# A two-branch decoder layer on eight cores: ScalarE's function tables loaded by hand instead of by the compiler

## The chip, the cores and the metric

The kernel runs on all 8 NeuronCores of one Trainium2 chip (two dies of four cores), each with TensorE (matrix products), VectorE, ScalarE, GpSimd and SyncE (which starts most DMAs). The cores don't talk to each other during the run. The metric is the time of one launch in microseconds, that of the slowest core.

## The reference

One decoder layer for a prompt of 1024 tokens and 8 single sample tokens, model width 1024. Two token mixers read the same normalised input: an RWKV-7 recurrence (16 heads of 64) and gated linear attention, GLA (4 heads with keys of 128 and values of 256). Their outputs are merged, and a SwiGLU feed-forward follows.

```python
xn = rmsnorm(h, norm_mix)
proj = xn @ w_in
# RWKV-7: w_log = -softplus(-(w0 + tanh(w_lo) @ w2)) - 0.5 ; decay = exp(-exp(w_log)) ; a = sigmoid(a0 + a_lo @ a2)
#   kk = kk / max(sqrt(sum(kk * kk)), 1e-12) ; S = S*decay - (S kk)(kk a) + v k ; o = S r ; group norm of o
# GLA: log_a = log_sigmoid(g_lo @ gla_a2 + gla_ab) / 16 ; chunked exp(cumsum(log_a)) ; rms norm of o
merged = sigmoid(gate_a) * rwkv_out + sigmoid(gate_b) * gla_out
h = h + merged @ w_o
h = h + (silu(gate) * up) @ ffn_w_down      # gate, up = rmsnorm(h, norm_ffn) @ ffn_w_gu
y = rmsnorm(h, norm_final)
```

What matters here is which functions ScalarE evaluates. Every inverse root is `exp(-0.5 * ln(x))`; every sigmoid is a tanh of half the argument; log_sigmoid is made of abs, exp and ln; the feed-forward uses silu.

## The kernel before

The program is written engine by engine, with semaphores between the engines; the order of each engine's instructions is the order in which its function writes them. ScalarE's function `_(act)` (from line 1008) is the one concerned. Its helper `f` (L1010) issues an activation, so nearly all of ScalarE's rows carry L1010. Its stages, which every core runs for its own last 128 prompt tokens and one sample (but with all tokens ahead of them in the recurrences):

- **First norm.** Squares of eight tiles of x (TensorE sums them), two casts of low-rank weights, then for three column blocks Ln (`N_RS`), and Exp. VectorE (L1298, L1295) makes the normalised input from it, and TensorE's first projections wait for that.
- **Four GLA heads** (`for h in range(GH)`). Abs, Exp, Ln give the decay; the copies of the sample's and the tokens' values (L1077, L1080) let TensorE go on with its value tiles; four Exps give the chunk decays; copies of keys (L1089), casts of the next head's weights (L1017), two Tanh of the output gate (`TGB`, which also empty bank 2 for the next gate product), a copy of the output (`OG`, L1099) and of the sample's key (`GKS`, L1101), which TensorE and VectorE (L1366) pass on to one another at the end of the head, the Square, and the Ln and Exp of the output norm.
- **Eight RWKV head pairs.** `first_phase(i, s)` is pair i's front part, cut into slots s that are laid beside the 16 steps of pair i-1's state chain (TensorE's four 64x64 products, then VectorE's L1426, one after the other). In it ScalarE has Tanh of decay (`LD`) and rate (`A`), Exp of the summed decay (`EP`, `B`), `A + 1`, `T0R` (a scaled copy of the receptance out of bank 6, for VectorE's L1392 and L1394), the Square of the keys, Ln and Exp of their length (`EM`), and the token-shift copies `mix`. VectorE takes L1392 and L1394 in the same queue in which its chain steps L1426 stand. `second_phase(i)` then has TensorE's gram products, a relay of 16x16 blocks through DRAM, VectorE's block inverses, and on ScalarE copies of transposes, the norm of pair i-1 (`norm_square`, `norm_root`: Ln and Exp), two copies `RH`, the Tanh of the gate `TG`, and the copies `U`.
- **The end.** The norm of pair 7, the output projection, the FFN norm (`inverse_rms(0)`: Ln, Exp), 22 Silu, the down projection, the last norm (`inverse_rms(1)`).

Of the kernel before, what the change touches and what calls it, by code (L numbers as in the profile page):

```python
# [15 lines left out]
ACT = mybir.ActivationFunctionType  # L16
ALU = mybir.AluOpType
AX = mybir.AxisListType

CORES = 8  # L20
P = 128
# [134 lines left out]
def hybrid_step(nc, xT, xo, gains, consts, w_lo, w_glo, mu_lo, w_gla, w_gla2, glapar, w_pair, par,  # L156
                gla_s, wkv_s, w_o, w_gu, w_d, yT, shT, wkvp, glap, wkvs, glas):
    with ExitStack() as ctx:
# [847 lines left out]

        @block.scalar
        def _(act):
            def f(out, in_, func, bias=0.0, scale=1.0):
                return nc.scalar.activation(out, in_, func, bias=bias, scale=scale)  # L1010

# [13 lines left out]
            def pair_high(i, part):  # L1025
# [6 lines left out]
                else:  # L1032
                    weight_high((part, i), WVH, src, D, pw[part], 16, g_vps, GH * (NG + 1))

            for kt in range(KT):
                act.wait_ge(x_loaded[kt], 16)
                if kt >= 2:
                    act.wait_ge(sq_used, kt - 1)
                f(N_SQ[kt % 2], XR[:, kt, 0:TS], ACT.Square).then_inc(sq_ready, 1)
# [9 lines left out]
            for kt in range(KT):  # L1049
                act.wait_ge(xn_ready, kt + 1)  # L1050
                nc.scalar.copy(XH[:, kt, :], XR[:, kt, :]).then_inc(x_hi, 1)

            for b, (c0, n) in enumerate(XB):
                act.wait_ge(done[b], JOB[b, "lo"])
                f(N_T0[:, 1 + c0:1 + c0 + n], bank[b][:, 0:n], ACT.Copy, scale=MULO[:, 0:1]).then_inc(mu_ready, 1)
# [6 lines left out]
            gla_high(0)  # L1062

            for h in range(GH):
                if h:
                    act.wait_ge(g_scan, h)
                else:
                    act.wait_ge(g_free, 1)
                for b, (c0, n) in enumerate(TB):
                    act.wait_ge(done[b], JOB[b, ("g decay", h)])  # L1070
                    f(E0[:, c0:c0 + n], bank[b][:, 0:n], ACT.Abs, GPAR[:, h:h + 1]).then_inc(g_abs, 1)
                act.wait_ge(g_abs, h * 3 + 3)
                f(E0, E0, ACT.Exp, scale=-1.0).then_inc(g_en, 1)
                act.wait_ge(g_en, h + 1)
                f(E0, E0, ACT.Ln, bias=1.0).then_inc(g_ln, 1)
                act.wait_ge(g_vps, h * (NG + 1) + 1)
                nc.scalar.copy(VSM[0:1, :], bank[3][0:1, 0:DV]).then_inc(g_v, 1)  # L1077
                for tt in range(NG):
                    act.wait_ge(g_vps, h * (NG + 1) + tt + 2)
                    nc.scalar.copy(VTM[:, tt, :], bank[4 - tt % 2][:, 0:DV]).then_inc(g_v, 1)  # L1080
                    if tt == 1:
                        act.wait_ge(g_scan, h + 1)
                        f(EPG, GB, ACT.Exp, scale=1.0 / GATE_NORM).then_inc(g_exp, 1)
                        f(EMG, GB, ACT.Exp, scale=-1.0 / GATE_NORM).then_inc(g_exp, 1)
                        f(GDM, GDE, ACT.Exp, scale=1.0 / GATE_NORM).then_inc(g_exp, 1)
                        f(GAS, LA[:, T:TS], ACT.Exp, scale=1.0 / GATE_NORM).then_inc(g_exp, 1)
                for q in range(2):
                    act.wait_ge(g_kt, h * 2 + q + 1)
                    nc.scalar.copy(KTM[:, 4 * q:4 * q + 4, :].rearrange("p a b -> p (a b)"), bank[5][:, :]).then_inc(g_ktm, 1)  # L1089
                if h + 1 < GH:  # L1090
                    gla_high(h + 1)
                else:
                    pair_high(0, "K")
                    pair_high(0, "V")
                for vt in range(VT):
                    act.wait_ge(done[2], JOB[2, ("g gate", h, vt)])
                    f(TGB[:, vt, :], bank[2][:, 0:NO], ACT.Tanh, scale=0.5).then_inc(out_of[2], 1)
                act.wait_ge(g_ops, h + 1)
                nc.scalar.copy(OG[:, :, 0:CG], bank[7][:, 0:DV].rearrange("p (a b) -> p a b", b=CG)).then_inc(g_og, 1)  # L1099
                act.wait_ge(g_kst, h + 1)  # L1100
                nc.scalar.copy(GKS[0:1, :], bank[6][0:1, DV:DV + P]).then_inc(g_ksm, 1)  # L1101
                act.wait_ge(g_os, h + 1)
                nc.scalar.copy(OG[:, :, OWN], bank[6][:, 0:VT]).then_inc(g_og, 1)
                act.wait_ge(g_og, h * 2 + 2)
                f(GSQ, OG, ACT.Square).then_inc(g_sq, 1)
                act.wait_ge(done[2], JOB[2, ("g norm", h)])
                f(GN, bank[2][:, 0:NO], ACT.Ln, EPS[2], 1.0 / DV).then_inc(out_of[2], 1)
                act.wait_ge(out_of[2], JOB[2, ("g norm", h)])
                f(GN, GN, ACT.Exp, scale=-0.5).then_inc(g_rt, 1)
# [9 lines left out]
            def first_phase(i, s):  # L1119
                def tanh(dst, job, b, bias):  # L1120
                    c0, n = TB[b]
                    act.wait_ge(done[b], JOB[b, (job, i)])
                    f(dst[:, c0:c0 + n], bank[b][:, 0:n], ACT.Tanh, PAR[:, i, bias:bias + 1], 0.5).then_inc(out_of[b], 1)

                for b in FULL:
                    if s == 0 and (i == 0 or b == 2):
                        mix(i, "K", b, P_MUK)
                for b in FULL:
                    if s == ENDS["W", b] + 1:
                        tanh(LD, "W", b, P_HW0)  # L1130
                    if s == ENDS["A", b] + 1:
                        tanh(A, "A", b, P_HA0)
                    if b == 2 and s == ENDS["R", 6] + 1:
                        act.wait_ge(r_done, i + 1)
                        f(T0R, bank[6][:, 0:RC], ACT.Copy, scale=PAR[:, i, P_MUR:P_MUR + 1]).then_inc(mu_ready, 1)
                    if s == ENDS["V", b] + 1:
                        mix(i, "V", b, P_MUV)
                if s == ENDS["A", 2] + 1:
                    for b in FULL:
                        act.wait_ge(out_of[b], JOB[b, ("A", i)])  # L1140
                    f(A, A, ACT.Copy, bias=1.0).then_inc(rate_ready, 1)
                if s == ENDS["W", 2] + 5:
                    act.wait_ge(ldr, i + 1)
                    f(EP[:, :, 1:65], B.rearrange("p (c t) -> p c t", t=CR), ACT.Exp).then_inc(ept, 1)
                    act.wait_ge(ept, i * 2 + 1)
                    f(B, B, ACT.Exp, scale=-1.0).then_inc(ept, 1)
                if s == ENDS["K", 2] + 2:
                    act.wait_ge(out_of[2], JOB[2, ("K", i)])
                    f(EM, K, ACT.Square, scale=PAR[:, i, P_KK:P_KK + 1]).then_inc(ksq, 1)
                if s == ENDS["N", 2] + 2:  # L1150
                    for b in FULL:
                        act.wait_ge(out_of[b], JOB[b, ("N", i)])
                    f(EM, EM, ACT.Ln).then_inc(kln, 1)
                    act.wait_ge(kln, i + 1)
                    f(EM, EM, ACT.Exp, scale=-0.5).then_inc(knorm, 1)
# [9 lines left out]
            def norm_square(i):  # L1165
                act.wait_ge(out_of[1], JOB[1, ("mean", i)])
                f(OS, O, ACT.Square).then_inc(var_sq, 1)
# [7 lines left out]
            def second_phase(i):  # L1175
# [29 lines left out]
                for b in range(2):  # L1205
                    act.wait_ge(done[b], JOB[b, ("RH", i)])
                    nc.scalar.copy(RH[:, 8 * b:8 * b + 8, :].rearrange("p c t -> p (c t)"), bank[b][:, :]
                                   ).then_inc(out_of[b], 1)
                if i:
                    act.wait_ge(merged, i)  # L1210
                act.wait_ge(done[2], JOB[2, ("G", i)])
# [8 lines left out]
                if i + 1 < NP:  # L1220
                    act.wait_ge(p_start, i + 2)
                    for b in range(2):
                        mix(i + 1, "K", b, P_MUK)

            act.wait_ge(p_start, 1)
            for i in range(NP + 1):
                for s in range(SLOTS):
# [4 lines left out]
                if i < NP:  # L1232
                    second_phase(i)

            norm_square(NP - 1)
            norm_root(NP - 1)

            def inverse_rms(n):
                act.wait_ge(ms_done, n + 1)
                f(RS, bank[4][:, 0:NO], ACT.Ln, EPS[0], 1.0 / D).then_inc(ms_ln, 1)  # L1240
                act.wait_ge(ms_ln, n + 1)
                f(RS, RS, ACT.Exp, scale=-0.5).then_inc(ms_rs, 1)

            for m in range(KT):
                act.wait_ge(h_ready, m + 1)
                f(SQ[:, m, :], H[:, m, :], ACT.Square).then_inc(sq2, 1)
            inverse_rms(0)
            for ft in range(FT):
                act.wait_ge(unit_done, KT + 2 * ft + 1)
                f(HID[:, ft, :], bank[(KT + 2 * ft) % NB][:, 0:NO], ACT.Silu).then_inc(silu_ready, 1)  # L1250
            for m in range(KT):
                act.wait_ge(y_ready, m + 1)
                f(SQ[:, m, :], H[:, m, :], ACT.Square).then_inc(sq2, 1)
# [472 lines left out]
```

## Time and profile before

| | us |
|---|---|
| two runs | 1205.34, 1265.63 |
| their median | 1235.49 |
| the profiled execution's own time | 1199.65 |
| span of its slowest core (core 3) | 1197.6 |
| around the span (1199.65 - 1197.6) | 2.05 |

The profile shows one execution on core 3. The span runs from the first instruction to the last; the 2.05 us are start and end around it. Times in the rows count from the span's start. "PEclk" is the share of full clock that TensorE was granted. The chain of waits follows the work that ended last back to what released it.

### The profile page before, as it was taken

The page shows a single profiled execution, that of the slowest core. Times are in us where ns is not written, and L with a number is a line of the kernel's source. Part 1 is how long each engine was busy: PE and PEld are TensorE (multiplying, and loading weights), DVE is VectorE, ACT ScalarE, POOL GpSimd, SP SyncE. Part 2 cuts the span into 40 slices and gives each one's busy share as a digit, 9 for nine tenths or more (in the row PEclk, how much of TensorE's full clock was granted, in tenths as well). Part 3 has the DMA queues.
Part 4 walks back from the last instruction along what each step waited for, and adds up shares of the span by engine and source line. Part 5 has one row for each costly group of instructions (what it writes and reads, how often), then busy time and mean ns, then how long its engine had stood idle before and what let it go on. Part 6 is the DMA issues. An engine that isn't in the chain of part 4 may idle for free.

```text
span 1197.6 us, 27278 instructions; the slowest of 8 cores (1171.6 to 1197.6 us)
## 1 busy us (share of the span) xinstructions
PE 1046.7 (87%) x12400; PEld 914.8 (76%) x12400; DVE 463.2 (39%) x1044; ACT 353.6 (30%) x577; POOL 134.6 (11%) x84
## 2 busy tenths in 40 slices
PE   5589999999797998997997997988979967689996
PEld 3479696969677967967967877778769657489996
DVE  0630606060424346354454454554463543210001
ACT  5331414142242043144043142350531430120001
POOL 0000000000221020121122022031211200000000
PEclk9599898989777867988988998998989977589998
DMA  7050202030112011112012021021120037169831
GB/s 239 2 158 1 91 30 84 36 101 1 51 55 58 3 56 36 26 56 60 3 57 58 3 75 41 26 56 37 56 43 20 2 87 237 35 203 326 290 146 67
DMA packets 73619, 90.22 MB, mean 75 GB/s; under 512 B 54160, under 2 KB 56416, under 8 KB 71328
## 3 DMA queue, kind: packets, MB, share of 16 engines
q1 hardware_dynamic: 72416, 85.84, 24.0%
q0 software_dynamic: 1088, 2.64, 0.7%
q8 instruction: 98, 1.61, 0.5%
q14 instruction: 17, 0.14, 0.0%
HBM read 80.06 MB, written 8.40 MB: 74 GB/s over the span
## 4 chain that ended last, share of the span: by engine, by line
PE 71%; DVE 13%; DMA 6%; ACT 5%; issue 3%; SPq 2%; DVEq 0%; ACTq 0%
PE bank L562 71%; DMA gram_relay<-phase 3%; ACT phase L1010 3%; DMA phase<-gram_relay 2%; ACT L1010 1%; DVE x_low L1295 1%; DVE phase L1509 1%; DMA phase<-in_w_glo 1%; DVE phase L1298 1%; DVE phase L1406 1%; DVE phase L1473 1%; DVE phase L1470 1%; DVE phase L1478 1%; DVE phase L1474 1%; DVE phase L1426 1%
## 5 line engine op out<-in xcount | busy, mean ns | idle before, releaser
L562 PE MATMUL bank<-phase,kept 64*64 64x64 f32 (+2 forms) x2368 | 221.6, 285 | 62.8 <-DVE kept L1514 37.3
L562 PE MATMUL bank<-phase 64*64 64x64 f32 (+3 forms) x4504 | 228.7, 238 | 37.4 <-DVE phase L1426 13.2
L562 PEld LDWEIGHTS bank<-phase 64*64 64x64 f32 (+3 forms) x4504 | 181.8, 144 | 92.4 <-issue 49.3
L562 PEld LDWEIGHTS bank<-phase,kept 64*64 64x64 f32 (+1 forms) x2368 | 193.7, 189 | 73.4 <-DVE kept L1514 38.5
L562 PE MATMUL bank<-kept 128*128 128x129 f32 (+5 forms) x816 | 167.8, 344 | 8.4 <-DVE kept L1458 4.2
L562 PEld LDWEIGHTS bank<-kept 128*128 128x128 f32 (+3 forms) x816 | 113.2, 197 | 51.5 <-issue 32.5
L562 PE MATMUL bank<-x_high,wk_high 128*128 128x342 f32 x312 | 111.1, 356 | 24.4 <-DVE x_low L1295 21.7
L1010 ACT ACTIVATE phase<-bank,kept 128x342 f32<-128x342 f32 (+2 forms) x120 | 63.1, 537 | 162.1 <-PE bank L562 159.1
L562 PE MATMUL bank<-x_low,wk_high 128*128 128x342 f32 x312 | 104.8, 336 | 0.0
L562 PE MATMUL bank<-x_high,wk_low 128*128 128x342 f32 x312 | 104.4, 335 | 0.0
L1010 ACT ACTIVATE phase<-phase 128x1025 f32<-128x1025 f32 (+4 forms) x93 | 77.1, 835 | 70.1 <-DVE phase L1618 39.0
L562 PE MATMUL bank<-kept,phase 64*64 64x64 f32 (+2 forms) x2072 | 91.8, 228 | 4.6 <-DVE kept L1540 4.1
L562 PEld LDWEIGHTS bank<-kept,phase 64*64 64x64 f32 (+2 forms) x2072 | 84.1, 143 | 9.0 <-DVE kept L1540 5.8
L562 PEld LDWEIGHTS bank<-x_high,wk_high 128*128 128x128 f32 x312 | 63.5, 204 | 32.0 <-issue 14.5
L562 PE MATMUL bank<-x_high,wv_high 128*128 128x342 f32 x216 | 80.0, 370 | 0.0
L1010 ACT ACTIVATE phase<-bank 128x512 f32<-128x512 f32 (+1 forms) x102 | 46.1, 478 | 112.8 <-PE bank L562 101.5
L1010 ACT ACT_TABLE_LOAD x56 | 71.8, 1283 | 21.5 <-DVE phase L1401 19.9
L562 PE MATMUL bank<-wv_high,x_high 128*128 128x256 f32 x256 | 73.7, 288 | 3.5 <-ACT phase L1077 3.3
L562 PE MATMUL bank<-wv_high,x_low 128*128 128x256 f32 x256 | 73.0, 285 | 0.0
L562 PE MATMUL bank<-wv_low,x_high 128*128 128x256 f32 x256 | 72.7, 284 | 0.0
L562 PE MATMUL bank<-x_low,wv_high 128*128 128x342 f32 x216 | 70.5, 326 | 0.0
L562 PE MATMUL bank<-x_high,wv_low 128*128 128x342 f32 x216 | 70.2, 325 | 0.0
(150 smaller groups left out, 1211.4 us busy)
## 6 DMA issues: line engine op xcount, KB each, us to landing
kept<-in_w_gu SPq DMA_DIRECT2D x44, 512.0 KB, 19.6
kept<-in_w_pair SPq DMA_DIRECT2D x32, 512.0 KB, 5.1
kept<-in_w_d SPq DMA_DIRECT2D x8, 1408.0 KB, 9.6
kept<-in_w_gla SPq DMA_DIRECT2D x8, 1024.0 KB, 6.6
phase<-in_xT SPq DMA_DIRECT2D x8, 513.0 KB, 9.3
kept<-in_w_gla SPq DMA_DIRECT2D x8, 512.0 KB, 6.8
gram_relay<-phase SPq DMA_DIRECT2D x16, 256.0 KB, 3.9
kept<-in_w_o SPq DMA_DIRECT2D x8, 512.0 KB, 9.7
```

Of the source, the lines that this page charges most:

```text
L562: return nc.tensor.matmul(out, lhsT, rhs, start=start, stop=stop)
L1010: return nc.scalar.activation(out, in_, func, bias=bias, scale=scale)
L1295: V_.tensor_tensor(XL[:, kt, :], XR[:, kt, :], XH[:, kt, :].bitcast(F32), ALU.subtract).then_inc(x_lo, 1)
L1298: V_.scalar_tensor_tensor(XR[:, kt, 0:TS], XR[:, kt, 0:TS], GAINS[:, 0, kt:kt + 1], N_RS, ALU.mult, ALU.mult).then_inc(xn_ready, 1)
L1406: V_.tensor_tensor_scan(B, CON[:, C_RR:C_RR + T], B, 0.0, ALU.mult, ALU.add).then_inc(ldr, 1)
L1426: V_.scalar_tensor_tensor(SS[(c + 1) % 2], bank[3][:, 0:HD], DC[:, c:c + 1], NS[:, c, :], ALU.mult, ALU.add).then_inc(s_ready, 1)
L1470: step(V_.tensor_tensor(tmp, GB8[:, :, k, k + 1:8].unsqueeze(3).to_broadcast([P, 2, n, k]), X8[:, :, k, 0:k].unsqueeze(2).to_broadcast([P, ...
L1473: step(V_.tensor_tensor(below, below, tmp, ALU.subtract))
L1474: step(V_.tensor_tensor(tmp3, L21.unsqueeze(2).to_broadcast([P, 8, 8, 8]), XI[:, 0:8, 0, 0:8].rearrange("p k b -> p b k").unsqueeze(1).to_ ...
L1478: step(V_.tensor_tensor(tmp3, XI[:, 8:16, 0, 8:16].unsqueeze(2).to_broadcast([P, 8, 8, 8]), PW.rearrange("p k b -> p b k").unsqueeze(1).to ...
L1509: V_.tensor_tensor(GL[:, cs, :], by_chunks(3 + hf), over(CON[:, C_MG:C_MG + CR], 8), ALU.mult).then_inc(gram_ready, 1)
```

## The change

```diff
+EXP_TANH, LN_EXP, SILU = 0, 6, 18
...
+            def tables(which):
+
+                nc.scalar.add_instruction(mybir.InstLoadActFuncSet(
+                    name=nc.get_next_instruction_name(), act_func_set_id=which, ins=[], outs=[]))
+
...
+            tables(LN_EXP)
             for kt in range(KT):
                 act.wait_ge(x_loaded[kt], 16)
...
+            tables(EXP_TANH)
             for b, (c0, n) in enumerate(XB):
                 act.wait_ge(done[b], JOB[b, "lo"])
...
             for h in range(GH):
+                if h == 0:
+                    tables(LN_EXP)
                 if h:
                     act.wait_ge(g_scan, h)
...
+                tables(EXP_TANH)
                 for vt in range(VT):
                     act.wait_ge(done[2], JOB[2, ("g gate", h, vt)])
                     f(TGB[:, vt, :], bank[2][:, 0:NO], ACT.Tanh, scale=0.5).then_inc(out_of[2], 1)
+                tables(LN_EXP)
                 act.wait_ge(g_ops, h + 1)
...
                     f(A, A, ACT.Copy, bias=1.0).then_inc(rate_ready, 1)
+                    tables(LN_EXP)
...
                     nc.scalar.copy(RH[:, 8 * b:8 * b + 8, :].rearrange("p c t -> p (c t)"), bank[b][:, :]
                                    ).then_inc(out_of[b], 1)
+                tables(EXP_TANH)
                 if i:
                     act.wait_ge(merged, i)
...
+            tables(EXP_TANH)
             act.wait_ge(p_start, 1)
             for i in range(NP + 1):
...
+            tables(LN_EXP)
             norm_square(NP - 1)
...
             inverse_rms(0)
+            tables(SILU)
             for ft in range(FT):
...
+            tables(LN_EXP)
             for m in range(KT):
                 act.wait_ge(y_ready, m + 1)
```

ScalarE's queue in the front part of a pair, before. The row with `receptance_done` is `T0R`; the one ahead of it is `A + 1`; the two after the loads are Ln and Exp of the key length.

```order
L1010 ACTIVATE phase<-phase 128x1025 [waits bank2_evacuated,bank1_evacuated,bank0_evacuated]
L1010 ACTIVATE kept<-bank,kept 128x131 [waits receptance_done]
L1010 ACT_TABLE_LOAD [waits bank2_evacuated,bank1_evacuated]
L1010 ACTIVATE phase<-phase 128x1025 [waits bank0_evacuated]
L1010 ACT_TABLE_LOAD
L1010 ACTIVATE phase<-phase 128x1025 [waits k_square_logs_ready]
```

And in the changed kernel:

```order
L1017 ACTIVATE phase<-phase 128x1025 [waits bank2_evacuated,bank1_evacuated,bank0_evacuated]
L1013 ACT_TABLE_LOAD
L1017 ACTIVATE kept<-bank,kept 128x131 [waits receptance_done]
L1017 ACTIVATE phase<-phase 128x1025 [waits bank2_evacuated,bank1_evacuated,bank0_evacuated]
L1017 ACTIVATE phase<-phase 128x1025 [waits k_square_logs_ready]
```

One load stands ahead of `T0R` now, and the two on either side of the Ln are gone.

ScalarE's queue at the end of a GLA head, before: gate Tanh, the copies `OG` and `GKS`, the sample's output, Square, Ln, Exp.

```order
L1010 ACTIVATE phase<-bank 128x129 [waits bank2_done] x2
L1099 COPY phase<-bank 128x2x128 [waits gla_out_done]
L1101 COPY phase<-bank 1x128 [waits gla_samplek_done]
L1103 COPY phase<-bank 128x2 [waits gla_sample_out_done]
L1010 ACTIVATE phase<-phase 128x258 [waits gla_out_ready]
L1010 ACT_TABLE_LOAD
L1010 ACTIVATE phase<-bank,kept 128x129 [waits bank2_done]
L1010 ACT_TABLE_LOAD
L1010 ACTIVATE phase<-phase 128x129 [waits bank2_evacuated]
```

And in the changed kernel:

```order
L1013 ACT_TABLE_LOAD
L1017 ACTIVATE phase<-bank 128x129 [waits bank2_done] x2
L1013 ACT_TABLE_LOAD
L1112 COPY phase<-bank 128x2x128 [waits gla_out_done]
L1114 COPY phase<-bank 1x128 [waits gla_samplek_done]
L1116 COPY phase<-bank 128x2 [waits gla_sample_out_done]
L1017 ACTIVATE phase<-phase 128x258 [waits gla_out_ready]
L1017 ACTIVATE phase<-bank,kept 128x129 [waits bank2_done]
L1017 ACTIVATE phase<-phase 128x129 [waits bank2_evacuated]
```

The two loads around the norm's Ln are gone; one stands ahead of the gate's two Tanh and one between them and the `OG` copy.

## Rows read from the trace of the kernel before

**Rows 1.** The page: its head, the chain's shares, the group of table loads.

```profile
span 1197.6 us, 27278 instructions; the slowest of 8 cores (1171.6 to 1197.6 us)
...
PE 71%; DVE 13%; DMA 6%; ACT 5%; issue 3%; SPq 2%; DVEq 0%; ACTq 0%
...
L1010 ACT ACT_TABLE_LOAD x56 | 71.8, 1283 | 21.5 <-DVE phase L1401 19.9
```

**Rows 2.** Chain of waits, first norm and head 0 (start us, us, what).

```profile
26.64 1.28 ACT L1010
27.93 1.42 ACT phase L1010 x3
29.37 1.28 ACT L1010
...
83.43 1.28 ACT L1010
```

**Rows 3.** Timeline of ScalarE, end of GLA head 0 (start us, us, engine, line, ...).

```profile
127.67 0.28 ACT L1010 ACTIVATE phase<-bank 128x129 f32<-128x129 f32 x1 [1.13 <-PE bank L562]
...
132.28 0.37 ACT L1099 COPY phase<-bank 128x256 f32<-128x256 f32 x1 [0.61 <-PE bank L562]
```

**Rows 4.** Timeline of ScalarE, front part of pair 0.

```profile
360.39 0.55 ACT L1010 ACTIVATE phase<-bank,kept 128x342 f32<-128x342 f32 x1 [2.64 <-PE bank L562]
```

**Rows 5.** Chain of waits, pair 0.

```profile
363.47 1.37 PE bank L562 x55
...
381.80 12.52 PE bank L562 x114
```

**Rows 6.** Timeline of ScalarE, front part of pair 4.

```profile
694.70 1.06 ACT L1010 ACTIVATE phase<-phase 128x1025 f32<-128x1025 f32 x1
695.66 0.35 ACT L1010 ACTIVATE kept<-bank,kept 128x131 f32<-128x131 f32 x1
```

**Rows 7.** Timeline of VectorE, front part of pair 4.

```profile
696.05 0.35 DVE L1392 SCALAR_TENSOR_TENSOR kept<-bank,kept 128x128 f32<-128x128 f32 x1 [0.64 <-ACT kept L1010]
...
696.86 0.27 DVE L1426 SCALAR_TENSOR_TENSOR phase<-bank,phase 128x64 f32<-128x64 f32 x1
```

**Rows 8.** Timeline of TensorE, front part of pair 4.

```profile
697.19 0.33 PE L562 MATMUL bank<-phase 64*64 64x64 f32 x4 [0.26 <-DVE phase L1426]
```

**Rows 9.** Timeline of VectorE and then of TensorE, front part of pair 2.

```profile
526.83 0.27 DVE L1426 SCALAR_TENSOR_TENSOR phase<-bank,phase 128x64 f32<-128x64 f32 x1
...
528.79 0.33 PE L562 MATMUL bank<-phase 64*64 64x64 f32 x4
```

**Rows 10.** Stretches of pairs 1, 2 and 4: busy us per engine, then PEclk, DMA share, GB/s.

```profile
395.00:458.00 63.00, 62.14 (x923) 49.02 (x922) 28.78 (x64) 16.39 (x26) 8.81 (x5) 0.74 0.09 28
...
522.00:529.00 7.00, 6.95 (x31) 4.14 (x31) 2.59 (x8) 3.05 (x6) 3.92 (x3) 0.54 0.72 233
...
659.00:711.00 52.00, 49.83 (x859) 40.53 (x859) 28.90 (x63) 16.63 (x26) 8.85 (x5) 1.00 0.11 35
```

**Rows 11.** Chain of waits: where the long TensorE block of pairs 1, 2, 4 and 5 starts.

```profile
394.69 59.70 PE bank L562 x807
...
488.00 23.86 PE bank L562 x663
...
658.94 23.87 PE bank L562 x663
...
741.53 23.86 PE bank L562 x663
```

**Rows 12.** Timeline of TensorE and ScalarE, the norm of pair 7 and the FFN norm.

```profile
1036.71 0.80 PE L562 MATMUL bank<-kept 128*128 128x129 f32 x2 [0.81 <-ACT kept L1010]
...
1039.66 0.31 ACT L1010 ACTIVATE kept<-kept 128x129 f32<-128x129 f32 x1
...
1058.80 1.95 PE L562 MATMUL bank<-phase,kept 128*128 128x129 f32 x16
...
1060.95 0.37 ACT L1010 ACTIVATE phase<-bank,kept 128x129 f32<-128x129 f32 x1
```

## The prediction

> **What bounds the kernel now.** I read the page first, then the chain of waits, then the timelines of single engines where the change puts or takes a load. The page [rows 1] says that TensorE's work is 71% of the chain that ended last, ScalarE's 5%, and that there are 56 table loads of 1283 ns. Together that is 71.8 us, 6% of the span of 1197.6 us. It would be wrong to take the saving from this number: 25 loads fewer are 25 x 1.28 = 32 us of ScalarE's time, but ScalarE mostly waits for TensorE, and a load in such a wait costs nothing. So the question is, load by load, whether somebody waits for what stands behind it. The chain names few loads: two in the first norm and one in head 0 [rows 2], one in pair 0, and two at each of the three norms at the end (rows 12 have what lies around those of the first two). In the other direction each load that is written in must be looked at in the same way, as it stands where the author wrote it and not where an idle stretch lies.
>
> **What one load costs on the path.** A load takes 1.28 us, and the Ln behind it begins 0.01 us after its end (26.64 + 1.28 = 27.92, and 27.93) [rows 2]. Between two activations that depend on each other a load that goes gives back 1.29 us. Between two that don't, it is more: in pair 4 T0R starts at 695.66, though the activation ahead of it runs from 694.70 to 695.76 [rows 6]; the two overlap by 0.10 us, and a load between them ends that: 0.10 + 1.28 + 0.03 for the two seams = 1.41 us.
> The Trainium skill (ScalarE: Activation LUTs, section "What ACT_TABLE_LOAD costs") gives the same 1283 ns and adds about 1380 ns of drain, 2.66 us for each switch. By the rows there is no such second part here; what it would do to the sum is among the rivals.
>
> **Removed, on the path.**
> First norm: both loads of rows 2 go; Ln then follows a cast that it doesn't depend on, Exp follows Ln in the same way. 2 x 1.29 to 2 x 1.41; I take -2.7. VectorE's normalising starts that much sooner, and TensorE waits for it.
> Head 0: the load at 83.43 [rows 2] between Exp and Ln. The new one stands ahead of Abs, in a wait. -1.3. (In heads 1 to 3 the same load lies beside TensorE's value tiles: 0.)
> Pair 0: before, a load stood ahead of the Ln and a second behind it. After, one load delays T0R and with it VectorE's queue, then Ln and Exp come back to back. The gram products at 363.47 [rows 5] wait for VectorE behind the shift of V, whose copy (360.39 [rows 4]) waits 2.64 us for TensorE. That copy can't come sooner: it ends at 360.94, and for VectorE's five short operations behind it I put 1.35 us, an estimate (in pair 4 four operations, L1392 to L1426, take 0.81 us and more by rows 7), so gram at 362.3. -1.15 (between 0, if the T0R delay eats it, and -1.9).
> Norm of pair 7: TensorE's sum runs from 1036.71 to 1037.51; Ln takes 0.37 (as the one in the last of rows 12), Exp could start at 1037.92 and started at 1039.66 [rows 12]. -1.74. The new load stands in the wait ahead of the Square.
> FFN norm: TensorE's sum ends at 1060.75 by the rows, Ln started at 1060.95 [rows 12], so the first load hid all but 0.2; the second gives 1.29. -1.47. The last norm is the same three steps, -1.47. Silu's load was in TensorE's shadow and stays there.
> Sum -9.83, bounds about -7.9 and -11.
>
> **Removed, off the path.** Seven pair norms lose two loads each beside the block relay and VectorE's block inverses, which end later; the Ln and Exp of the key length in pairs 1 to 7 lose two each beside TensorE's value products. What ended last there stays: 0. That is where most of the 32 us goes.
>
> **Added, on the path.**
> GLA heads: the load ahead of the two gate Tanh has a wait of 1.13 us to hide in (the first of [rows 3]), so 1.28 + 0.03 - 1.13 = 0.18 shows; the next gate product of TensorE waits for bank 2. The load behind the second Tanh has 0.61 us (the second of [rows 3]) until the OG copy could begin; 1.28 + 0.03 - 0.61 = 0.70 late. Behind OG are GKS and the hand-overs that end the head, and TensorE has nothing else. Head 3 has a longer wait ahead of its Tanh, only the second counts. 3 x 0.88 + 0.70 = +3.34 (bounds 0 to 4 x 1.6).
> Pairs 1 to 7: the new load is ahead of T0R. VectorE's L1392 waits for T0R, and behind it in VectorE's queue is the chain step L1426 at 696.86; TensorE waits for that one (0.26 us idle before 697.19) [rows 7, 8]. Nothing lies between: 1.41 us late at T0R is 1.39 late at TensorE, and TensorE works without a pause from there to the pair's gram, so nothing is made up. The loads that go in this slot (Ln, Exp) wouldn't have been late.
> How often? In pair 2 the same L1426 is over at 527.10 and TensorE takes it up at 528.79 [rows 9]: 1.69 us of room, because TensorE had the lower of its two levels (1.2 GHz) for most of that stretch, a granted clock of 0.54 [rows 10]. Pair 3 looks like 2. In pair 1 the clock is 0.74 over 63 us and TensorE is busy for 62 of them [rows 10]: hidden too. Pairs 4 to 7 run at 1.00 (pair 4's stretch in rows 10) and pay. 4 x 1.39 = +5.56 (bounds 0, all hidden, and 7 x 1.41 = 9.87).
> The gate's Tanh in each pair: a load of 1.3 us behind the RH copies. TensorE's block of 12.5 us from 381.80 [rows 5] runs over it with the next pair's key products: 0. Without that cover it would be 8 x 1.4 = 11 us. The loads ahead of x's squares, the decay's Abs, the last Square and the first Silu stand in waits: 0.
>
> **Sum.** -9.83 + 3.34 + 5.56 = -0.93 us. On the profiled execution's own 1199.65 us (span 1197.6 and 2.05 around it): 1198.7 us. The two runs shown are 1205.34 and 1265.63, the profiled one lies 5.7 under the first, and their median of 1235.49 is that of an ordinary and a disturbed run; my number stands against the ordinary ones. A measurement here tells about 2%, 24 us, from no change.
>
> **Rivals.**
> A, the writing-in costs nothing. If VectorE or TensorE has room at T0R and at OG that the timelines don't show, only the gains are left: 1199.65 - 9.83 = 1189.8. Against it: 0.26 us and 0.61 us are measured waits, on TensorE and ScalarE.
> B, slower: T0R late in every pair, and the clock with it. The place is the chain step behind L1392 in pairs 1 to 7. Seven exposed give 9.9 instead of 5.6; and TensorE's longer wait may cost it the upper level for the products after it, as in pairs 2 and 3, which take (658.94 - 488.00) / 2 = 85.5 us against 82.6 for pair 4 to 5 [rows 11]. Four more such pairs are 4 x 2.9 = 11.6. 1199.65 - 9.83 + 3.34 + 9.87 + 11.6 = 1214.6. It decides once more than one pair falls to the slower length; for it speaks that pairs of 85.5 and 82.6 us do the same work, against it that they came with the same short wait ahead. A stretch like pair 1's, 93.3 us [rows 11], on two pairs more would bring it over 2%.
> C, ScalarE's queue is the bound everywhere. Then all 25 loads count: 1199.65 - 32 = 1167.6. Its 5% of the chain [rows 1] speaks against it.
> D, a load that is written in costs more than one placed by the compiler, because it empties the engine. With its 1.28 us doubled to 2.56 the insertions on the path become 4 x 1.98 + 3 x 1.46 + 4 x 2.67 = 23.0: 1199.65 - 9.83 + 23.0 = 1212.8. Against it: it is the same instruction, and seams of 0.01 to 0.02 us are all that rows 2 have (27.93 + 1.42 = 29.35, then the load at 29.37).
> The Trainium skill's drain (ScalarE: Activation LUTs, "What ACT_TABLE_LOAD costs") would be such a price.
> E, that the compiler still adds its own: the order of the changed kernel shows 31 loads and none beside them. No chance.
>
> **How the numbers follow.** The forecast 0.72, A 0.10, B 0.10, C 0.03, D 0.05. A and B bound the range; other cores than core 3 end at 1171.6 us and later [rows 1], so a run in which core 3 has no stretch of 0.74 may be some 11 us shorter: 1188 to 1215. Faster by over 2% is C and a little of the rest, 0.04; slower by over 2% is the far end of B and D, 0.06; within 2% is 0.90.
>
> **What would show it.** 31 loads, about 39.7 us in sum. Two loads fewer in the chain of the first norm, and VectorE's first normalising 2.7 us sooner. In the heads the OG copy starts 0.70 us after TensorE's products are done, not at once. In pairs with full clock T0R starts 1.3 us after the end of A + 1 instead of 0.1 before it, VectorE waits for it, and TensorE idles some 1.6 us instead of 0.26 at that chain step; the pairs get 1.4 us longer. The tail from the last square to the output is 1.5 us shorter. I am wrong if pairs 4 to 7 keep their length, if TensorE's clock in them is not what it was, or if Ln and Exp out of the common set take another time than 1.06 us for 1025 columns.

## The result and the profile after

The changed kernel takes 1222.56 us (median of 43 runs, 1197.72 to 1304.31), the kernel before 1208.99 (42 runs, 1183.66 to 1275.38). The ratio is 1.0135, with a 95% interval of 1.0087 to 1.0183: some 16 us slower. Forecast were 1198.7 us and a gain of 0.93. Ratios here leave out executions in which a die was disturbed, and medians don't; the profiled execution of the changed kernel was such a one, so its rows below are from core 5, on the other die; where spans are compared they come from the first experiment's repeat of the kernel.

The groups of instructions have what was forecast of the loads themselves, 25 fewer at the same 1283 ns:

```profile
L1013 ACT ACT_TABLE_LOAD x31 | 39.8, 1283 | 1.3 <-PEq L1730 0.8
```

The chain of waits in the first norm and head 0 of the changed kernel, core 5 (start us, us, what) has no load any more where [rows 2] had three:

```profile
27.42 1.04 ACT wv_high L1024
28.46 2.45 ACT phase L1017 x6
30.94 2.48 DVE phase L1317 x2
...
80.43 1.07 ACT phase L1017
81.52 1.06 ACT phase L1017
```

From the start of the second cast to VectorE's first normalising it is 3.52 us; on core 5 of the kernel before it was 6.36, with these rows of its chain:

```profile
23.43 1.04 ACT wv_high L1017
24.49 1.28 ACT L1010
...
27.22 1.28 ACT L1010
...
29.79 2.48 DVE phase L1298 x2
```

That is 2.84 us, and 2.7 were forecast. The gains came. So look where a load was written in. The end of GLA head 0, ScalarE and then TensorE, core 5 of the changed kernel (start us, us, engine, line, ..., idle before and what ended it):

```profile
126.23 1.28 ACT L1013 ACT_TABLE_LOAD   x1
127.52 0.38 ACT L1112 COPY phase<-bank 128x256 f32<-128x256 f32 x1
...
128.09 0.69 PE L564 MATMUL bank<-phase 1*128 1x256 f32 x2 [1.00 <-ACT phase L1114]
```

In the second of [rows 3] the OG copy waited for TensorE; now it stands behind the load, and TensorE waits for the copy after it. The place is as forecast. Then the front part of pair 4, ScalarE, VectorE and TensorE, core 5 of the changed kernel; it answers to [rows 6], [rows 7] and [rows 8]:

```profile
685.41 1.06 ACT L1017 ACTIVATE phase<-phase 128x1025 f32<-128x1025 f32 x1
686.49 1.28 ACT L1013 ACT_TABLE_LOAD   x1
687.79 0.37 ACT L1017 ACTIVATE kept<-bank,kept 128x131 f32<-128x131 f32 x1
...
688.19 0.35 DVE L1411 SCALAR_TENSOR_TENSOR kept<-bank,kept 128x128 f32<-128x128 f32 x1 [2.07 <-ACT kept L1017]
...
689.01 0.27 DVE L1445 SCALAR_TENSOR_TENSOR phase<-bank,phase 128x64 f32<-128x64 f32 x1
...
687.17 0.32 PE L564 MATMUL bank<-x_low,wv_high 128*128 128x342 f32 x1
...
689.33 0.48 PE L564 MATMUL bank<-phase 64*64 64x64 f32 x4 [1.69 <-DVE phase L1445]
...
690.19 0.49 PE L564 MATMUL bank<-x_low,wv_high 128*128 128x342 f32 x1
```

Read it as one chain: load, T0R, R, chain step, TensorE. TensorE idles 1.69 us where it idled 0.26 (some 1.6 were forecast). What wasn't in the sum stands in the last two rows of TensorE: the same product of 342 columns takes 0.32 us before the wait and 0.49 after it. The stretches show why (busy us per engine, then granted clock, DMA share, GB/s), first of the changed kernel, pair 4, then of the kernel before, pair 3, both core 5 (with TensorE's chain step ahead of it):

```profile
684.00:689.00 5.00, 3.64 (x25) 2.07 (x21) 1.79 (x6) 4.01 (x5) 2.24 (x2) 1.00 0.92 320
689.00:696.00 7.00, 6.67 (x29) 5.58 (x30) 1.55 (x6) 2.12 (x2) 5.96 (x3) 0.52 0.01 2
696.00:704.00 8.00, 8.00 (x77) 6.62 (x76) 5.18 (x9) 1.20 (x5) 0.59 (x1) 0.99 0.01 2
```

```profile
589.90 0.33 PE L562 MATMUL bank<-phase 64*64 64x64 f32 x4 [0.26 <-DVE phase L1426]
...
588.00:595.00 7.00, 6.74 (x48) 5.23 (x48) 2.76 (x10) 5.32 (x6) 6.25 (x4) 1.00 0.41 162
```

For some 7 us after the wait TensorE has the lower of its levels, 0.52; those 7 us hold 29 matmul records, the stretch before holds 48. The chain of waits puts a price on both parts. Pair 3, core 5, the kernel before and then the changed one:

```profile
577.32 4.12 PE bank L562 x26
589.90 11.56 PE bank L562 x100
607.04 4.21 DMA gram_relay<-phase
```

```profile
589.80 4.12 PE bank L564 x26
603.82 12.98 PE bank L564 x100
622.38 4.16 DMA gram_relay<-phase
```

From the piece of 4.12 us to the next it was 12.58 us and is 14.02 (1.44 more: the wait), the block behind it 11.56 and now 12.98 (1.42 more: the clock), and the relay starts 32.58 instead of 29.72 us after the first. All that in pair 3, which was forecast to hide the load.

Which segments pay is seen when the launch is cut at ScalarE's casts of the value weights (`wv_high`), which occur once per head and pair, and at the first Silu. The first column is the mean of the six cores of the profiled kernel before whose clock was 0.913 or more; cores 2 and 3 had 0.888 and 0.886. The others are means of eight cores. Us:

```
segment                                 before  forecast  changed  pair load late  GLA load late  both late
first cast to head 1's cast               96.8     -4.0      91.7        91.9           91.4         91.4
head 1's cast to pair 0's                181.4     +2.6     184.9       184.9          182.4        182.4
pair 0's cast to pair 1's                 79.1     -0.5      82.7        82.4           80.5         79.7
pair 1's cast to pair 7's                498.7     +4.2     514.8       502.3          513.0        499.4
pair 7's cast to the first Silu          167.3     -1.8     169.0       163.1          168.6        164.2
first Silu to the end                    120.9     -1.5     119.1       118.7          118.9        119.1
sum                                     1144.2     -0.9    1162.3      1143.2         1154.8       1136.3
```

The fourth row is the result: 16.1 us lost where 4.2 were forecast. The last three columns belong to experiments.

### The profile page after: what moved, and what is told of

The parts are those of the page before. It is cut to its first block, busy times and chain, and to the rows that moved or that the text cites. A ratio compares the mean times of both kernels' runs of the same rounds, so it can differ in the third digit from the quotient of the medians.

```text
span 1216.7 us, 27253 instructions; the slowest of 8 cores (1199.7 to 1216.7 us)
## 1 busy us (share of the span) xinstructions
PE 1051.7 (86%) x12400; PEld 925.8 (76%) x12400; DVE 464.0 (38%) x1044; ACT 323.3 (27%) x552; POOL 134.6 (11%) x84
## 4 chain that ended last, share of the span: by engine, by line
PE 68%; DVE 14%; ACT 7%; DMA 6%; issue 3%; SPq 2%; DVEq 0%; ACTq 0%
PE bank L564 68%; ACT phase L1017 3%; DMA gram_relay<-phase 3%; DMA phase<-gram_relay 2%; ACT L1013 1%; DVE phase L1425 1%; DVE x_low L1314 1%; DVE phase L1528 1%; DVE phase L1317 1%; DVE phase L1492 1%; DVE phase L1489 1%; DVE phase L1497 1%; ACT wv_high L1024 1%; DVE phase L1493 1%; SPq L396 1%
## 5 line engine op out<-in xcount | busy, mean ns | idle before, releaser
L564 PE MATMUL bank<-phase,kept 64*64 64x64 f32 (+2 forms) x2368 | 237.8, 294 | 67.9 <-DVE kept L1533 49.5
L564 PE MATMUL bank<-phase 64*64 64x64 f32 (+3 forms) x4504 | 226.0, 236 | 54.8 <-DVE phase L1445 23.0
L564 PEld LDWEIGHTS bank<-phase,kept 64*64 64x64 f32 (+1 forms) x2368 | 211.6, 199 | 78.7 <-DVE kept L1533 50.6
L564 PE MATMUL bank<-kept 128*128 128x129 f32 (+5 forms) x816 | 158.2, 331 | 8.5 <-DVE kept L1477 2.5
L564 PEld LDWEIGHTS bank<-kept 128*128 128x128 f32 (+3 forms) x816 | 108.4, 189 | 47.6 <-issue 29.0
L1445 DVE SCALAR_TENSOR_TENSOR phase<-bank,phase 128x64 f32<-128x64 f32 x128 | 36.0, 281 | 73.4 <-PE bank L564 72.5
```

What stands on the lines that cost most here:

```text
L564: return nc.tensor.matmul(out, lhsT, rhs, start=start, stop=stop)
L1445: V_.scalar_tensor_tensor(SS[(c + 1) % 2], bank[3][:, 0:HD], DC[:, c:c + 1], NS[:, c, :], ALU.mult, ALU.add).then_inc(s_ready, 1)
```

## The experiments

The theory after the profile: T0R late in all seven pairs 1 to 7, and TensorE's clock falling behind the wait. The rivals: a load that costs more than its 1.28 us, the GLA heads, or Ln and Exp that come late themselves. Each run was timed beside the kernel before on the same chip: the moved loads, singly and together, and the six copies on one chip (1191.36 us for before); the repeat of the changed kernel, R taken later, the load written twice and the three copies on a second (1190.87); the last two and the twelve copies on a third (1195.41, and 1196.23 beside the twelve copies).

**The changed kernel again**, for rows of all its cores.

> The changed kernel itself on the chip of the next three, so that they can be set against it. Both theories: ratio to before 1.0135 (1.009 to 1.018).

Measured: 1206.42 us, ratio 1.0120 (1.0104 to 1.0137), cores from 1191.4 to 1204.4 us. The step from a pair's scan (L1425, before L1406) to the first operations of its second part on VectorE, which prepare the gram products (L1513, before L1494; one expectation below calls them the block inverses), mostly 20.9 us before, is 22.2 or 22.3 in 10 of 56 pairs and 23.3 to 25.2 in 46. (On the six cores of before that stand in the table it is 20.8 to 21.2 in 36 of 42 and 23.4 to 23.5 in 6.)

The granted clock sorts these pairs. In the 10 it is 1.00 from 9.5 us behind the scan on: the wait alone. In 33 (23.7 to 25.2) it is 1.00 from 3 to 7 us behind the scan, ahead of the late T0R, and 0.50 to 0.53 from 9.5 to 11, behind the wait. In 13 (23.3 to 23.5) it had fallen to 0.50 or 0.51 already ahead of T0R and is 1.00 again from 11 us on. The 6 pairs of before had it low at the same place (0.50 to 0.52) and are as long, so in such a pair the load costs nothing. One of each on core 0: pair 1, a stretch of the low clock ahead of T0R, with no wait at the chain step behind it; pair 2, which waits and loses the clock; pair 4, which waits as long and keeps it.

```profile
429.00:433.00 4.00, 3.90 (x18) 2.24 (x18) 1.03 (x4) 3.84 (x5) 1.04 (x1) 0.50 0.79 194
...
520.28 0.33 PE L564 MATMUL bank<-phase 64*64 64x64 f32 x4 [1.70 <-DVE phase L1445]
...
521.00:522.50 1.50, 1.50 (x9) 1.14 (x8) 0.00 (x0) 1.47 (x2) 1.50 (x2) 0.50 0.35 128
...
692.05 0.33 PE L564 MATMUL bank<-phase 64*64 64x64 f32 x4 [1.70 <-DVE phase L1445]
...
692.50:694.00 1.50, 1.50 (x12) 1.22 (x13) 0.39 (x2) 1.43 (x2) 1.50 (x2) 1.00 0.57 202
```

**The pair's load behind T0R.**

```diff
...
                     f(A, A, ACT.Copy, bias=1.0).then_inc(rate_ready, 1)
-                    tables(LN_EXP)
...
                 if s == ENDS["N", 2] + 2:
+                    tables(LN_EXP)
                     for b in FULL:
                         act.wait_ge(out_of[b], JOB[b, ("N", i)])
```

> The changed kernel with one move: in each pair the load of the ln/exp set stands behind T0R, ahead of the waits of the Ln of the key length. Theory 1 (the load ahead of T0R holds up VectorE's L1392 and with it the chain step, TensorE waits 1.7 us there and loses the upper clock level for the products behind it): T0R again 6.0 us after the start of VectorE's scan L1406 (before 6.0, changed 7.4), gram evacuation queue L1494 20.9 us after it in a pair of an undisturbed core (before 20.9, changed 23.4 to 23.7), seven pairs 2.8 us shorter, in all some 20 us less than the changed kernel, ratio to before 0.995 (0.99 to 1.00). Theory 2 (loads written by hand, or the common set, cost more wherever they stand): nothing is gained, ratio stays at 1.013.

Measured: 1188.64 us, ratio 0.9973 (0.9953 to 0.9994). Same number of loads; one of each pair stands further down. ScalarE and TensorE, pair 4, core 5, and the stretch behind:

```profile
677.35 0.35 ACT L1017 ACTIVATE kept<-bank,kept 128x131 f32<-128x131 f32 x1
677.72 1.28 ACT L1013 ACT_TABLE_LOAD   x1
...
678.88 0.33 PE L564 MATMUL bank<-phase 64*64 64x64 f32 x4 [0.26 <-DVE phase L1445]
...
679.00:686.00 7.00, 7.00 (x54) 5.60 (x54) 2.71 (x8) 2.67 (x4) 6.98 (x3) 1.00 0.14 56
```

The wait is 0.26 us again and the granted clock 1.00; in none of the 56 pairs does the clock fall behind the wait. The position of this one load makes the difference between slower and faster.

**The GLA load behind the square.** `tables(LN_EXP)` of the heads moves from behind the two Tanh to behind `f(GSQ, OG, ACT.Square)`.

> The changed kernel with one move: in each GLA head the load behind the gate's Tanh stands behind the Square, ahead of the Ln. Theory 1: the OG copy starts with the end of its products again, TensorE's wait for the sample key's copy goes from 1.00 to 0.34 us, each head is 0.7 us shorter, and with the clock that falls behind the longer wait up to 2 us: 3 to 7 us less than the changed kernel, ratio to before 1.008 to 1.011; pairs stay at 85.7 us. Theory 2: ratio 1.013.

Measured: 1197.61 us, 1.0047 (1.0028 to 1.0066), more gained than expected. A part stands in the chain of waits, head 3's block of core 5, in the changed kernel and in this one:

```profile
321.43 18.40 PE bank L564 x90
```

```profile
319.13 17.00 PE bank L564 x90
```

Before, it took as long as in this one:

```profile
317.83 17.04 PE bank L562 x90
```

The load ahead of OG had cost that block 1.4 us as well, and TensorE did the same 90 matmuls: again its clock (5 us of it at 0.55 in the changed kernel, 0.80 here).

```profile
323.00:328.00 5.00, 5.00 (x20) 5.00 (x20) 1.61 (x7) 1.66 (x3) 0.00 (x0) 0.55 0.00 0
```

```profile
320.00:325.00 5.00, 5.00 (x28) 5.00 (x28) 1.61 (x7) 2.34 (x4) 0.00 (x0) 0.80 0.01 3
```

**Both moves.**

> Both moves in one kernel: 31 loads, none of them on the path except the first at the start. Theory 1: the gains of the removed loads are left, 8 to 10 us, so ratio to before 0.992 (0.985 to 0.998), and it is the fastest of the four. Theory 2: 1.013.

Measured: 1179.80 us, 0.9896 (0.9856 to 0.9935), the fastest. Within this chip and by the ratios, times 1191 us: the pair's load costs 1.0047 - 0.9896, 18.0 us, the GLA load 0.9973 - 0.9896, 9.2, and 12.4 us of gain are left (9.83 forecast). The interval of this run makes each of the three uncertain by some 5 us.

**The kernel before with T0R late, and no load touched.** Six copies of 24 columns, each waiting for the one ahead, go in front of T0R. They write to a place of their own; the rest of the edit shifts the count of their semaphore where the last two norms wait on it.

```diff
...
                     if b == 2 and s == ENDS["R", 6] + 1:
+                        for n in range(6):
+                            if i or n:
+                                act.wait_ge(ms_ln, i * 6 + n)
+                            f(IDLE, GAINS.rearrange("p a b -> p (a b)"), ACT.Copy).then_inc(ms_ln, 1)
                         act.wait_ge(r_done, i + 1)
                         f(T0R, bank[6][:, 0:RC], ACT.Copy, scale=PAR[:, i, P_MUR:P_MUR + 1]).then_inc(mu_ready, 1)
```

> The kernel before, its 56 automatic loads untouched, with six copies of 24 columns on ScalarE ahead of T0R in each pair, some 1.2 us in sum, which nobody reads. Theory 1 (time at this place is what counts, not the table): T0R about 7.2 us after the scan's start, pairs at 85 to 86 us, 15 to 22 us slower than before, ratio 1.012 to 1.018. Theory 2 (tables): within 2 us of before, ratio 1.00. If the direct delay counts alone, without the clock: 7 x 1.2 = 8 us, ratio 1.007.

Measured: 1218.61 us, ratio 1.0112 (1.0072 to 1.0152). T0R starts 7.4 us after the scan, as in the changed kernel (6.0 before). No table load is added or moved here, and the kernel loses 13.3 us (8.6 to 18.1), a little less than was expected of the lateness; with no effect beyond the delay it would be 9.8. The moved load cost 18.0 at the same lateness; the two agree within their intervals and no closer. In the traces they are nearer: the step from the scan is 2.1 us longer on average with the six copies than before, and 2.1 longer with the load ahead of T0R than behind it (both with the GLA load late). So a delay without any load gives the loss. That the ratio of 1.0112 is near the changed kernel's 1.0120 says nothing, as the latter has gains and the GLA load in it too.

**VectorE takes R later, in the changed kernel.** T0R stays late; R's shift moves in VectorE's queue behind the chain step.

```diff
...
-                    if b == 2 and s == ENDS["R", 6] + 1:
+                    if b == 2 and s == ENDS["R", 6] + 7:
                         dve.wait_ge(mu_ready, mu0 + 4)
...
```

> The changed kernel, all loads where they are; only VectorE takes the receptance (L1392, L1394 of before) six slots later, so that three chain steps stand ahead of them instead of behind. Theory 1 (the delay reaches TensorE through VectorE's queue alone): T0R stays 7.4 us behind the scan's start, but TensorE's wait at the chain step goes below 0.3 us, scan's start to L1494 is 20.9 us or a little less, seven pairs some 2.8 us shorter, ratio to before 0.995 (0.99 to 1.00). Rival: what counts is ScalarE itself being late (Ln, Exp, the copies of V behind the load): L1494 stays at 22 to 25 us, ratio 1.013.

Measured: 1187.64 us, 0.9972 (0.9959 to 0.9984). Pair 3, core 5, ScalarE, VectorE and the stretch:

```profile
597.68 0.37 ACT L1017 ACTIVATE kept<-bank,kept 128x131 f32<-128x131 f32 x1
...
599.45 0.34 DVE L1411 SCALAR_TENSOR_TENSOR kept<-bank,kept 128x128 f32<-128x128 f32 x1
...
599.00:606.00 7.00, 6.97 (x50) 5.49 (x49) 3.94 (x9) 1.61 (x2) 5.91 (x3) 1.00 0.01 4
```

R now waits for nobody. T0R is as late as in the changed kernel (7.4 us after the scan) and costs nothing; 17.6 us (1.0120 - 0.9972) come back by a move in VectorE's queue alone. In this run Ln and Exp come earlier too, so it can't rule them out; the trace of the changed kernel does. There Ln starts 9.4 us after the scan in 43 of 56 pairs, against 9.3 in most pairs before, and Exp at 10.5 against 11.6. They were not late. (With the six copies they were, by 1.4 us each, so that run alone doesn't exclude them.)

**The load written twice.** `tables(LN_EXP)` stands two times ahead of T0R.

> The changed kernel with the load ahead of T0R written twice. Theory 1: T0R 8.7 us behind the scan's start (7.4 and 1.3 more), TensorE's wait there some 3.0 us, L1494 1.3 us later or, if the lower clock lasts longer as well, up to 2.5 us; seven times: 9 to 18 us over the changed kernel, ratio to before 1.021 to 1.030. Rival (only the clock counts, and it has fallen already): within 5 us of the changed kernel.

Measured: 1202.95 us, 1.0104 (1.0084 to 1.0123). That is the rival's number, but says nothing for it, since nothing was doubled: the profile has 31 loads, as without the edit, and T0R still starts at 7.4. So the second load, of the set that is already there, did not run. The run is a third measurement of the changed kernel, and says nothing on the price of two.

**Half the delay**: the kernel before with three such copies.

> The kernel before with three of the six copies ahead of T0R, about 0.65 us. If the direct delay alone counts here: 7 x 0.65 = 4.6 us, ratio 1.004, L1494 21.5 us behind the scan's start. If the clock falls already with this wait: L1494 at 23 to 24, some 15 us, ratio 1.010 to 1.012.

Measured: 1196.84 us, 1.0048 (1.0035 to 1.0061), what the delay alone was expected to give. T0R at 6.6. The step from the scan is 21.4 or 21.5 in 41 of 56 pairs, and over 23 in 15; in all 15 the clock had fallen ahead of T0R. Behind a wait this short it fell in none.

**Twice the delay**: twelve copies.

> The kernel before with twelve copies of 24 columns ahead of T0R instead of three or six: T0R starts some 2.7 us later than in the kernel before (three made it 0.6 us late, six 1.4), with no table load moved. This asks how the cost of a late T0R grows, which the kernel with the load written twice could not answer. Theory, delay plus a fixed step for the clock: TensorE's wait grows by another 1.35 us, and the fall of its clock costs what it cost with six copies, so the step from the scan to the block inverses is 25.0 us in most pairs (23.7 + 1.35) and the time is 13.3 + 7 x 1.35 = 22.8 us over the kernel before, ratio 1.019. Rival 1, the clock's share grows with the wait: the whole cost doubles, 26.5 us from the scan to the block inverses and ratio 1.022 to 1.023. Rival 2, something else takes over (VectorE or the next pair's products hide a part of it): ratio under 1.016.

Measured: 1233.71 us, 1.0315 (1.0292 to 1.0338), worse than all three expectations. T0R is at 8.9, 2.9 us late and not 2.7. The step is 23.7 or 23.8 in 17 of 56 pairs, and 25.1 to 27.7 in 39. The 17 look like the wait alone (20.9 + 2.9), but in all of them the clock was 0.50 to 0.52 ahead of T0R; in the other 39 it fell behind the wait. No pair kept it. Pair 2 on core 5, TensorE and then the stretches:

```profile
522.77 0.48 PE L563 MATMUL bank<-phase 64*64 64x64 f32 x4 [3.17 <-DVE phase L1431]
...
522.00:529.00 7.00, 6.23 (x27) 5.14 (x28) 1.99 (x7) 4.68 (x4) 4.89 (x3) 0.50 0.01 2
```

The same rows with six copies and with three, pair 2, core 5:

```profile
515.09 0.33 PE L563 MATMUL bank<-phase 64*64 64x64 f32 x4 [1.64 <-DVE phase L1431]
...
515.00:522.00 7.00, 6.91 (x40) 5.75 (x40) 1.59 (x6) 4.89 (x5) 5.76 (x3) 0.76 0.22 88
```

```profile
515.90 0.33 PE L563 MATMUL bank<-phase 64*64 64x64 f32 x4 [0.89 <-DVE phase L1431]
...
516.00:523.00 7.00, 7.00 (x52) 5.59 (x54) 2.71 (x8) 5.24 (x5) 6.39 (x3) 1.00 0.06 25
```

The three runs make a series. The loss is the ratio times the time of before, with its interval; "waits alone" is seven times the lateness; the last column is how much longer the seven steps from the scan are in the profiled execution, as a mean of the cores, than on the six cores of before.

```
T0R late by   waits alone   loss by the ratio      beyond the waits   seven steps
0.6 us            4.2        5.7 (4.2 to 7.3)            1.5              5.0
1.4 us            9.8       13.3 (8.6 to 18.1)           3.5             14.3
2.9 us           20.3       37.7 (34.9 to 40.4)         17.4             30.0
```

In the third run much is added beyond the waits, and the idea of a fixed step for the clock (22.8 us) falls. The first rival, a doubling of the six copies' 13.3, was too small as well; but the moved load cost 18.0 us at the same lateness, and twice that would fit. So whether the cost grows faster than the wait is not shown. The steps hold 30.0 of the 37.7 us; the rest was not taken apart.

**Everything late and early**: both moves, R later, and the head's EXP_TANH load ahead of the copies of keys.

> The kernel with both loads moved (ln/exp behind T0R and behind the Square), and two moves more: VectorE takes the receptance six slots later, and the exp/tanh load of a GLA head stands ahead of the two key copies, where ScalarE waits 11 us for TensorE, instead of ahead of the gate's Tanh. Theory 1: TensorE's 0.26 us at the chain step go, 7 times, and with them pairs in which the clock fell, the gate's 0.2 us in three heads: 2 to 6 us less than with the two moves alone, ratio to before 0.986 (0.980 to 0.991). Rival: L1392 among the chain steps of the V products costs VectorE's queue what it gives, same as the two moves alone, 0.990.

Measured: 1187.04 us, 0.9933 (0.9915 to 0.9951): the rival's number, and not the further gain.

**Both moves again**, on the same chip as that one.

> The two moves alone once more beside it, for their distance: ratio to before 0.990 (0.985 to 0.994).

Measured: 1185.67 us, 0.9920 (0.9898 to 0.9942). So the two further moves gain nothing, and the version with both loads late is 0.8 to 1% (9.6 and 12.4 us) faster than the kernel before, in both measurements.

## Why the prediction was wrong

- **Gains on the path: right, but for pair 0.** The first norm gave 2.84 us (2.7). First cast to head 1's cast: 5.1 (4.0 forecast). First Silu to the end: 1.8 (1.5). The gain of 1.15 us in pair 0 didn't come: on core 5 the scan to the gram products of VectorE takes 21.33 us before (336.30 to 357.63) and after (341.26 to 362.59). Its own lower bound, 0, "if the T0R delay eats it", was the number, and only in part the reason: with both loads late, T0R is on time and the step is 21.0 us on all eight cores, 0.3 shorter. The rest of the 1.15 wasn't there to be had. What ended last ahead of the gram products of core 5 was then GpSimd's work, which the prediction had not looked at:

```profile
344.01 3.32 POOL kept L532
...
348.33 1.22 DVE phase L1439
```

With both insertions out of the way the gains are 12.4 and 9.6 us in two measurements, against 9.83.
- **GLA heads: place right, size too small.** +3.34 were forecast (bounds 0 to 6.4), 9.2 us measured for the second load alone. The table has 2.5 us of it in the heads up to pair 0's cast, about 0.8 a head where 0.70 were forecast. About 2.7 lie behind that, where head 3's block ran at a lower clock, and 2.9 in pairs 1 to 6. These are nearly all in pair 1: with the GLA load early its step from the scan is 23.4 or 23.5 us on all eight cores, the clock down ahead of T0R, and with it late 20.8 or 20.9 on all eight (with the pair's load behind T0R both times). Over the profiled executions of the changed kernel and its variants pair 1 has that fall on 36 of 40 cores with the GLA load early and on 1 of 32 with it late. Why a load in the heads does this to pair 1 wasn't tried. The rest lies below what single executions can tell. Against the kernel before, the heads keep 1.0 us even with the load late, in the direction of the 0.18 that each head was to pay for the first load.
- **The failed step: "Pairs 4 to 7 run at 1.00 and pay. 4 x 1.39 = +5.56".** Measured is 18.0 us. Two things were wrong in it. *Which pairs*: the room of 1.69 us in pair 2 [rows 9] was real, and such a pair hides the load (13 of 56 in the repeat), but it belonged to core 3, which had 0.54 and 0.74 there [rows 10]; on the six cores with 0.913 or more, pairs 1 to 3 have the short step from the scan (20.8 to 20.9 us), and core 5 shows the chain step late by 0.26 us at full clock in pair 3 (the row at 589.90 above), as in pair 4. Those cores had spans from 1171.6 us, up to 26 short of core 3, and the load used up that lead. The page's core had the lowest clock of the eight and was not the typical one. Seven pairs by 1.41 are 9.9. *What a wait costs*: the sum had nothing for the clock. Measured is 18.0 / 7 = 2.6 us a pair for 1.4 us of lateness (17.6 / 7 = 2.5 by VectorE's queue, 13.3 / 7 = 1.9 with the six copies), as TensorE works at its lower level behind the wait in 33 of the 56 pairs.
- **Rival B was it**, with a chance of 0.10: T0R late in all seven, and the clock with it, 1214.6 us. Its price for the clock was taken on four pairs of 2.9 us; measured it is some 1.2 us on seven, plus the block of head 3. So its total, 15.0 us over the profiled execution where about 16 were measured, is near by luck: it had 21.5 us for the pairs where 18.0 were measured and 3.34 for the heads where the second load alone cost 9.2. The argument held against it, that full-clock and low-clock pairs came with the same short wait ahead, was no evidence: a wait of 1.7 us did not occur there.
- **Rival A** (the writing-in is free) holds only once both loads are moved. **C** (all loads count) falls: 25 loads fewer gave 12.4 us at best. **D**, the doubled price, falls too: T0R is 1.41 us late by the forecast and 1.4 in the trace, 686.49 + 1.28 = 687.77 with the next activation at 687.79, and six copies of the same length make it as late. The Trainium skill (ScalarE: Activation LUTs, section "What ACT_TABLE_LOAD costs") has about 1.4 us of drain beside the 1283 ns; between these rows no run here has room for it.
- **The range** ended at 1215, B's sum. On the profiled execution's 1199.65 us the ratio of 1.0135 is 1215.8 us (1210.1 to 1221.6 with its interval). The chance of 0.90 for "within 2%" came out, for a change that was slower by 1.35% and not faster by 0.08%.

## What to carry to other kernels

A load or any other filler of ScalarE is priced by who waits for the instruction behind it, not by its length: the same 31 loads gave 1.2% more than the kernel before or, with two of the twelve calls moved down a few instructions, 1% less. Before a wait is called covered, read the same place on several cores; the slowest core of a profile may be slow because of a low clock, and its slack is then its own. And where dense TensorE work stands on both sides of a wait, price the wait with what the clock does behind it; here 1.4 us became some 2.5. Sort the places by their granted clock before taking a mean: two steps of nearly the same length, 23.4 and 23.7 us, had opposite causes here, the clock low ahead of the wait or behind it.

## What the runs showed of the hardware

- After idling 1.69 us between dense products TensorE had a granted clock of 0.52 over the next 7 us, and took 0.49 instead of 0.32 us for 342 columns. After 3.17 us it was 0.50, after 1.64 us in another pair 0.76, after 0.89 us in one pair 1.00. It isn't a fixed reaction: of 56 pairs with the same lateness of 1.4 us, 33 had the lower level behind the wait, 13 had it already ahead, and 10 lost the wait alone. With 0.6 us of lateness it fell behind the wait in none of 56.
- The fall goes with the place. With six copies pair 1 kept the clock behind the wait on all eight cores (step 22.2 us), and pair 2 lost it there on all eight (23.7 us).
- A table load written for the set that is already there does not run: with the load ahead of T0R doubled, 39 were written, and 31 ran.
- Ln and Exp take the same time from the set that has both as from single sets: 1.06 or 1.07 us for 1025 columns either way.
